# A two-layer decoder trunk: square root as exp of half a logarithm, and two shifts of TensorE work

### Which function is being tuned?

```python
def chunked_sgu_mixer(h, w_in, ln_w, ln_b, w_s, b_s, w_out):      # layer A
    u, v, g = jnp.split(h @ w_in, 3, axis=-1)
    v = layer_norm(jax.nn.gelu(v), ln_w, ln_b)
    ...
    s = jnp.einsum('gts,bnsgc->bntgc', jnp.tril(w_s), v) + b_s
    return (jax.nn.gelu(u) * s * jax.nn.silu(g)) @ w_out

def rglru_mixer(h, ...):                                          # layer B
    xb, g = jnp.split(h @ w_in, 2, axis=-1)
    xc = causal_conv4(xb) + conv_b
    r = sigmoid(xh @ gate_a_w + gate_a_b)
    i = sigmoid(xh @ gate_x_w + gate_x_b)
    log_a = -8.0 * r * softplus(-lam)
    a = exp(log_a)
    bterm = sqrt(-expm1(2 * log_a)) * (i * xc)                    # sqrt(1 - a^2)
    h_t = a_t * h_(t-1) + bterm_t                                 # scan over time
    return (h * silu(g)) @ w_out

# x: (8, 2048, 1024) float32; x += A(rms_norm(x)); x += B(rms_norm(x)); rms_norm(x)
```

### What was edited?

The root becomes two passes over AQ, Ln and then Exp with scale 0.5, and the constant under it becomes 0.0625 + 2^-27. In the last block it runs for each tile at its own slot instead of for three tiles together. The weights' transposes go from slot 4 to slot 7, the row sums from slot 8 to 10. Block 2's output units start one slot later in the last stage, and VectorE takes the norm's evacuations ahead of them there. Some slots and the order of some work within a slot also move.

```diff
 X_K = ((10, 12, 14, 16, 18, 20, 22, 24, 27, 29, 31, 33),
-       (7, 9, 10, 13, 16, 18, 21, 24, 27, 29, 31, 33),
-       (9, 10, 12, 13, 16, 18, 21, 24, 27, 29, 31, 33))
+       (8, 10, 11, 13, 16, 18, 21, 24, 27, 29, 31, 33),
+       (9, 10, 12, 13, 16, 18, 22, 24, 27, 29, 31, 33))
...
-ROOTS = 3
-SQ_AT = by_slot((x_slot(m + ROOTS - 1 - m % ROOTS) + 1 if m >= ALONE else x_slot(m | 1) + 3, m) for m in range(NB))
+SQ_AT = tile_slots(2, pair=3)
...
+OB_LAST = (1, 1, 2, 2, 3, 3, 3, 4)
 def ob_slot(tb, i):
-    return SLOTS * (tb + 2) + (OB_K[i] if tb < 2 else i // 2)
+    return SLOTS * (tb + 2) + (OB_K[i] if tb < 2 else OB_LAST[i])
...
-PARTS = (HALF, 9, 10, 11, 12)
-PART_AT = by_slot((TAIL + (10, 11, 12, 12, 12, 13, 13, 14)[i], i) for i in range(8))
+PARTS = (HALF, 8, 10, 12)
+PART_AT = by_slot((TAIL + (10, 11, 12, 12, 12, 13, 14, 14)[i], i) for i in range(8))
...
-NSC_AT = norm_slots((31, 31, 32, 32), (3, 4, 6, 7), (-2, -1, 0, 1))
+NSC_AT = norm_slots((31, 31, 32, 32), (3, 3, 6, 7), (-2, -1, 0, 1))
...
-X_AFTER = (3, 5, 5, 7)
+X_AFTER = (5, 7, 9, 9)
+WT_SLOT, RS_SLOT = 7, 10
...
-                if s == 0 and k == 4:
+                if s == 0 and k == WT_SLOT:      # TensorE: transposes of ws_raw
...
-                if s == 0 and k == 8:
+                if s == 0 and k == RS_SLOT:      # TensorE: row sums
...
         # TensorE, mixed stages (the list of PSUM banks likewise)
                 transposes_at(g)
-                outputs_of_B(g)
                 outputs_of_A(g)
                 gates_at(g)
+                outputs_of_B(g)
...
-        e.memset(sixt[:, :], 0.0625)
+        e.memset(sixt[:, :], 0.0625 + 2.0 ** -27)
...
         # GpSimd, last stage
                 inputs_by_root(g)
+                loads(g)
                 powers(g)
                 squares(g)
-                loads(g)
...
         def roots(g):
             for m in SQ_AT.get(g, ()):
                 w.wait_ge(s_a2, m + 1)
-                e.activation(out=aq_buf(m)[:, :], in_=aq_buf(m)[:, :], func=AF.Sqrt,
-                             scale=-0.0625, bias=sixt[:, 0:1]).then_inc(s_e, 1)
+                e.activation(out=aq_buf(m)[:, :], in_=aq_buf(m)[:, :], func=AF.Ln,
+                             scale=-0.0625, bias=sixt[:, 0:1]).then_inc(s_ln, 1)
+            for m in SQ_AT.get(g, ()):
+                w.wait_ge(s_ln, m + 1)
+                e.activation(out=aq_buf(m)[:, :], in_=aq_buf(m)[:, :], func=AF.Exp,
+                             scale=0.5).then_inc(s_e, 1)
...
         # ScalarE, mixed stages
                 g_tanh(g)
+                bf16_copies(g)
+                roots(g)
                 final_squares(g)
-                roots(g)
-                bf16_copies(g)
                 gate_tanh(g)
...
         # VectorE, last stage
+                norm_evacs(g)
                 outputs_of_B(g)
-                norm_evacs(g)
                 means(g)
...
         # VectorE, mixed stages
                 gated_g(g)
+                outputs_of_B(g)
+                final_scales(g)
                 gated_inputs(g)
-                final_scales(g)
                 outputs_of_A(g)
-                outputs_of_B(g)
                 scans(g)
```

More of the change, by code:

```diff
@@ L454, in build_program @@
     s_ix = sem("s_ix")
+    s_ln = sem("s_ln")
     s_e = sem("s_e")
@@ L970, in units_of_A @@
                 v_unit(s, k)
-                if s == 0 and k == 4:
+                if s == 0 and k == WT_SLOT:
                     w.wait_ge(s_mask, 1)
@@ L978, in units_of_A @@
                         ins.then_inc(s_wsT, 1)
-                if s == 0 and k == 8:
+                if s == 0 and k == RS_SLOT:
                     w.wait_ge(s_const, 3)
@@ L1361, in units_of_A @@
                            in_=vn[:, j, nb * 512:(nb + 1) * 512]).then_inc(s_bn, 1)
-                if s == 0 and k == 5:
+                if s == 0 and k == WT_SLOT + 1:
                     for half in range(2):
@@ L1368, in units_of_A @@
                     e.tensor_copy(out=wcT[:, :, :], in_=wcT_f[:, :, :]).then_inc(s_wc, 1)
-                if s == 0 and k == 9:
+                if s == 0 and k == RS_SLOT + 1:
                     w.wait_ge(d_bs, 16)
```

### What does the profiler show before the change?

The page is one execution under the profiler, slowest core; times in us unless marked ns, Lnnn a source line. Parts: engine busy times, 40 slices in busy tenths (PEclk is TensorE's granted clock), DMA queues, the critical chain, the costliest instruction groups (busy, mean ns, idle before and its releaser), DMA issues.

```text
span 878.5 us, 14942 instructions; the slowest of 8 cores (867.4 to 878.5 us)
## 1 busy us (share of the span) xinstructions
PE 786.4 (90%) x4716; PEld 459.3 (52%) x4716; DVE 583.2 (66%) x881; ACT 486.1 (55%) x755; POOL 366.6 (42%) x321
## 2 busy tenths in 40 slices
PE   3799999898998999998998999899898999877882
PEld 2344478443444586565444487466344467743462
DVE  2366561467877863736898784555899775568877
ACT  5232430555777854464665864426774764269862
POOL 4004451103665643034475644113566555015762
PEclk9899999999999999999899999999999999998997
DMA  9998999999896699874989899895989994700004
GB/s 177 187 158 158 185 178 215 166 161 158 148 165 94 93 175 188 194 103 69 140 154 216 113 179 172 171 146 67 132 147 187 135 180 44 102 1 0 1 25 169
DMA packets 103021, 119.79 MB, mean 136 GB/s; under 512 B 2464, under 2 KB 97568, under 8 KB 102944
## 3 DMA queue, kind: packets, MB, share of 16 engines
q0 software_dynamic: 78816, 79.43, 66.0%
q1 hardware_dynamic: 24128, 39.40, 14.8%
HBM read 183.57 MB, written 14.68 MB: 226 GB/s over the span
## 4 chain that ended last, share of the span: by engine, by line
PE 43%; DVE 21%; DMA 13%; issue 11%; ACT 8%; POOL 3%; DVEq 1%; ACTq 0%; POOLq 0%; SPq 0%
PE ps L878 9%; PE ps L900 8%; PE ps L867 7%; PE ps L947 6%; DMA stg<-a_pk 5%; DVE THI L1485 5%; PE ps L925 4%; PE ps L917 4%; DVE XC L1444 4%; DMA x<-xa 4%; PE ps L852 2%; DVE TH L1398 2%; DVE GU L1402 2%; DMA ws_raw<-a_w_s 2%; DMA vw<-a_pk 1%
## 5 line engine op out<-in xcount | busy, mean ns | idle before, releaser
L878 PE MATMUL ps<-hTA,stg 128*128 128x512 bf16 x1024 | 238.4, 387 | 17.4 <-DVE TH L1398 8.5
L878 PEld LDWEIGHTS ps<-hTA,stg 128*128 128x128 bf16 x1024 | 99.6, 99 | 138.6 <-issue 33.4
L773 POOL TENSOR_TENSOR vn<-TH,GU 128x512 bf16<-128x512 f32 x64 | 90.1, 1408 | 124.3 <-DVE TH L1409 122.5
L1444 DVE SCALAR_TENSOR_TENSOR XC<-ps,par_sb,XC 128x511 f32<-128x511 f32 x144 | 107.7, 748 | 15.2
L900 PE MATMUL ps<-stg,vn 128*128 128x256 bf16 x1024 | 114.9, 273 | 2.9 <-DMA stg<-a_pk 1.6
L900 PEld LDWEIGHTS ps<-stg,vn 128*128 128x128 bf16 x1024 | 99.9, 98 | 16.6 <-issue 3.9
L917 PE MATMUL ps<-hTB,winB 128*128 128x512 bf16 x384 | 91.7, 382 | 4.5 <-DVE XC L1444 2.4
L925 PE MATMUL ps<-hTB,winB 128*128 128x512 bf16 x384 | 92.3, 392 | 2.0 <-DVE TH L1409 2.0
L683 POOL DMA_DIRECT2D stg<-a_pk x56 | 52.0, 930 | 70.5 <-PE ps L900 31.8
L788 POOL TENSOR_TENSOR AQ<-AT 128x512 f32<-128x512 f32 x42 | 47.4, 1145 | 70.0 <-ACT AT L1107 70.0
L1128 ACT ACTIVATE vn<-ps 128x512 bf16<-128x512 f32 x64 | 37.3, 593 | 69.1 <-PE ps L867 69.0
(11 more groups left out here) (125 smaller groups left out, 1209.0 us busy)
## 6 DMA issues: line engine op xcount, KB each, us to landing
stg<-a_pk POOLq DMA_DIRECT2D x56, 1024.0 KB, 14.0
xa<-x SPq DMA_DIRECT2D x40, 512.0 KB, 9.1
stg<-b_out POOLq DMA_DIRECT2D x12, 768.0 KB, 11.5
x<-xa SPq DMA_DIRECT2D x12, 512.0 KB, 10.9
winB<-b_in POOLq DMA_DIRECT2D x4, 1536.0 KB, 38.1
out<-xa SPq DMA_DIRECT2D x12, 512.0 KB, 6.4
vw<-a_pk POOLq DMA_DIRECT2D x4, 1024.0 KB, 22.6
rt<-x SPq DMA_DIRECT2D x4, 512.0 KB, 9.2
```

What stands on the lines that cost most here:

```text
L773: e.tensor_tensor(out=vn[:, :, cc * 128:(cc + 1) * 128], in0=TH[cc % 2][:, :].rearrange("p (j t) -> p j t", j=4), in1=GU[cc % 2][:, :].rea ...
L878: ins = e.matmul(b[:, :], lhsT=wt[:, h, dk, n0:n0 + 128], rhs=hTA[:, dk, :], start=(dk == 0), stop=(dk == 7))
L1444: ins = e.scalar_tensor_tensor(out=xc_buf(m)[:, sh:512], in0=x_bank(m)[:, 0:512 - sh], scalar=par[:, P_CW + t * 12 + c:P_CW + t * 12 + c + 1],
```

### How fast was the old version?

| what | value |
|---|---|
| measured time, 3 runs | 882.31 us (881.63 to 884.02) |
| profiled execution | 880.13 us, its span 878.5 us |
| the eight cores' spans | 867.4 to 878.5 us, granted clock 0.971 to 0.982 |
| TensorE busy | 786.4 us (90%) |
| VectorE, ScalarE, GpSimd busy | 583.2, 486.1, 366.6 us |
| TensorE busy, 0 to 60 us | 39.1 us |
| TensorE busy, 180 to 400 us | 207.9 us of 220 |
| last block, 760 to 820 us: PE, VectorE, ScalarE | 47.7, 43.8, 41.2 us of 60 |
| last block, 820 to 878 us: PE, VectorE, ScalarE | 38.6, 44.9, 32.2 us of 58 |
| table loads at L1228 (root), L1107 (Exp), L1186 (Tanh) | 22, 15, 8, of 1.283 us each |
| table loads at L1111 (Exp) and, right behind it, L1114 (Ln) | 1, 0 |
| decay's Exp over 128x512 (L1107) | 48, 807 ns each |

### What happened to the run time?

The edit cost 1.8% of the run time.

The changed kernel takes 897.23 us in the median of six runs, the kernel before 881.97 us: a ratio of 1.0181 (95% interval 1.0151 to 1.0211), 1.8% slower. One of the six executions (949.89 us) came at a lower granted clock on one die, and the five others have a median of 895.82 us; such executions are left out of the ratios and of the experiments' times, and the last two experiments have no ratio, as the kernel before came only so on their chip (896.01 to 904.22 us). The forecast was 872 us, with 863 to 889 as the range. The profiled execution took 899.11 us, its span is 897.6 us and its eight cores' spans run from 885.2 to 897.6 us.

A forecast was written before the change was run, and what follows sets the result against it. TensorE, 90% busy, was taken to bound the mixed stages, something else both ends. Gains of 5 (start), 4 (last block) and 3 us (first x tile), less about 2 for queueing, gave -10 us: 872 us, range 863 to 889.

The forecast's parts named there:

- That the set of Ln and Exp also holds Tanh: ScalarE's root: one table set serves Ln, Exp and Tanh, so the loads at the root go; chance two in three.
- The period of the last block falls from 5.9 us a tile towards VectorE's 5.3: Last block: without loads or waiting for groups of three, tiles come faster, gaining 3 to 5 us over twelve tiles.
- The mixed stages: 36 added Exps and 18 vanished loads cancel: Mixed stages, ScalarE: 25 us of added Exps against 23 us of vanished table loads, so no net change.
- The start, 5 us back from transposing the gating weights three units later: Start, TensorE: three more V units cover nearly all of the 5.89 us wait; roughly 5 us reach the end.
- The first x tile some 5 us earlier, of which 3 remain: Head of last stage: block 2's first two output units no longer stand ahead; some 5 us sooner, perhaps 3 remain.
- The strongest way to slower: Last block: Ln and Exp's set lacks Tanh, 24 loads instead of 9, about 893 us; slower overall had chance 0.23.
- The other moved slots and orders, put at about 2 us lost to queueing: Allowance in the whole kernel's sum: less about 2 us of the gains, lost to new queueing.

The follow-up runs named there:

- the last two experiments: Changed kernel with Exp for Ln, root not computed: 860.8 and 864.0 us; changed kernel with Sqrt, three tiles together, head put back: 868.46, 868.62 and 874.11 us.

### Why was the prediction wrong?

The main cause of the slower time (897.2 us against 882.0) is that ScalarE's table loads, which were to vanish with the new root, stayed and grew. Ln and Exp share a table set that does not serve Tanh, so in the last block every tile crosses from one set to the other and back: 25 loads of 1.283 us where there were 9. With the first pass run as Exp, in the set of Tanh (this leaves the root out), and all passes, order and waits unchanged, the last block had no load and took 98.2 us instead of 126.3, and the kernel 860.8 and 864.0 us.

With the loads there, two costs add up. All moves kept, the four forms of the root gave these ratios to the kernel before: Sqrt for three tiles together 0.9849, Sqrt tile by tile 1.0011, Ln and Exp for three together 1.0070, Ln and Exp tile by tile 1.0181. So the tile-by-tile order with its 16 more loads costs 1.1 to 1.6% (10 to 14 us), and the second pass over the tiles 1.7 to 2.2% (15 to 20 us), somewhat more. Without the loads both together are no cost that shows.

**That the set of Ln and Exp also holds Tanh, taken at two in three: wrong, and the step that failed.** It was inferred from Tanh having run in the sets of Gelu and Exp. But the trace before had no Tanh behind Ln. The only Ln stands in the prologue (L1114), and the next function that needed a load was a Gelu (L1128):

```profile
4.87 1.28 ACT L1111 ACT_TABLE_LOAD   x1 [4.87 <-DMA par_sb<-par]
6.17 0.21 ACT L1111 ACTIVATE k<-par_sb 128x12 f32<-128x12 f32 x1
6.47 0.21 ACT L1114 ACTIVATE k<-k 128x12 f32<-128x12 f32 x1
20.52 1.28 ACT L1128 ACT_TABLE_LOAD   x1 [3.12 <-PE ps L867]
```

That Tanh runs in two sets says nothing of a third. The rows could not decide it, so it deserved no better than even chances. The trace after shows the load ahead of each Tanh behind a root.

**The period of the last block falls from 5.9 us a tile towards VectorE's 5.3, a gain of 3 to 5 us: wrong as forecast, right in direction without the loads.** The period rose to 8.0 us, with ScalarE busy 45.58 of 48.08 us. With the loads gone it was 5.1 us, and ScalarE was the fuller engine, not VectorE: over four tiles (775.83 to 796.34 us) they were busy 19.75 and 18.43 of 20.51 us. VectorE's 5.3 was too high as well; over six tiles of the kernel before (783.93 to 819.27 us) it was busy 28.05 us, 4.7 a tile. Tile by tile costs 13.3 us of last block with Sqrt, when each tile has its two loads. With no loads the last block took 98.2 us tile by tile; what three tiles together would take there was not run.

**The mixed stages: 36 added Exps and 18 vanished loads cancel: wrong, for the same reason.** No load vanished there: all 16 more loads lie in the last block. The Exps alone stayed, and with Sqrt in their place the mixed stages took 584.6 us instead of 590.5 (with the last block's roots by threes, 586.0 instead of 591.3). The change as a whole took 3.1 us more there than the kernel before, as its moved slots gave a part back. Had the loads gone, the added Exps would have been free: on one chip the mixed stages took 583.2 us with the first pass as Exp and no load at the root, and 583.8 us with Sqrt.

**The start, 5 us back from transposing the gating weights three units later: right in kind, too large.** Alone on the kernel before these moves gave a ratio of 0.9965, some 3 us. The wait of 5.89 us fell to 2.25 us, and a wait of 1.92 us for the third V weight took its place. The term took the time behind the wait as free of other waits. It also let the whole gain reach the end: the U units behind the V units started 1.9 us sooner on the median core (57.6 against 59.5 us), and layer A's work on block 0 ended 0.9 us sooner.

**The first x tile some 5 us earlier, of which 3 remain: right for the 5 us, open for the 3.** The stretch from layer A's end to that tile fell from 16.6 to 11.0 us on the median core. With block 2's output units put back in front, in the kernel with the old root, head and last block together took 118.0 us instead of 116.0. That is 2 us, but from two chips, whose times for the same work ahead of it differed by 3.6 us.

**The strongest way to slower, about 893 us: this is what happened, at 897.23 us.** Its sum was near: 27 us more ScalarE work in the last block, and the trace has 16 loads and twelve second passes, 28 us. It put 19 of them on the path. Against the kernel with the old root and all moves kept, the last block grew by 21.3 us. The mixed stages, for which it had nothing, grew by 4.5 us. The range was at fault as well: its upper end of 889 us lay below the time of a way out that was given nearly one chance in four.

**The other moved slots and orders, put at about 2 us lost to queueing: mis-sized.** All moves with the old root took 870.4 us, a ratio of 0.9849, some 13 us under the kernel before, where start and head were to give 8 and the queueing to take 2. The start's moves account for some 3 of them. Beside the kernel with those alone, on the same chip, the mixed stages were 4.6 us shorter (586.0 against 590.6) and the end 1.6 us (13.8 against 15.4). Which of the moves did that was not taken apart. The new root took all of it and 15 us more.

### What carries over to other kernels?

Before a function is replaced by others on ScalarE, list for each one which loaded set it ran in and what ran beside it without a load. A pair that was never seen in one set is an open question, and a kernel with one function swapped answers it in one run. As long as the replacement sits in another set than its neighbours, keep it in batches: here three tiles together saved 13.3 us of last block with Sqrt and 10.8 us with Ln and Exp. Going one by one did well only where no load was left (98.2 us). When the engine that gains work is already busy nine tenths of a stretch (31.38 of 35.34 us here), most of what is added arrives in the time: 21.3 of 28 us.

### What was not expected of the hardware?

While ScalarE delays TensorE, TensorE also loses clock. In the last block of the changed kernel TensorE waits 3.74 us for a tile's XCB, and the granted clock falls from 1.00 to 0.50 within that wait, at 789.21 us. The same eight matmuls then take about twice as long in this tile as in the next, where the wait was 1.88 us:

```profile
790.50 0.59 PE L939 MATMUL ps<-XCB,waB 128*128 128x512 bf16 x1 [3.74 <-ACT XCB L1223]
790.88 0.63 PE L941 MATMUL ps<-XCB,wxB 128*128 128x512 bf16 x1
791.30 3.62 PE L929 MATMUL ps<-hTB,winB 128*128 128x512 bf16 x8
...
799.14 0.38 PE L939 MATMUL ps<-XCB,waB 128*128 128x512 bf16 x1 [1.88 <-ACT XCB L1223]
...
799.57 1.89 PE L929 MATMUL ps<-hTB,winB 128*128 128x512 bf16 x8
```

The granted clock was 0.50 over the 3.62 us and 1.00 over the 1.89 us: the levels of 1.2 and 2.4 GHz. In the kernel without loads at the root TensorE waited 1.07 us a tile in the stretch shown and the granted clock over four tiles (775.83 to 796.34 us) was 1.00. This is the likely reason, argued and not isolated, why twelve Exps of 7.5 us in all lengthened the last block by 10.5 us when the tiles went by threes. Over the whole last block that kernel's granted clock was 0.897 on the median core, where the one with Sqrt had 0.968. Its own eight cores point the same way: two of them had 0.95 and took 109.9 and 110.6 us, the six others 0.90 to 0.91 and 113.9 to 116.3 us.

A load of 1.283 us costs ScalarE some 1.4 us. The function behind it starts within 0.02 us of its end (795.63 + 1.28 = 796.91, and Ln starts at 796.93), 1.31 us after the function ahead of it ended (795.02 + 0.60 = 795.62). Where no load stands between two functions, the second starts before the end of the first: in the kernel without loads at the root, the tile's tanh (L1210) ends at 789.42 us (788.82 + 0.60) and the next pass starts at 789.31.
